# Recurrence gates with both matrices of a 64-feature block side by side

## The edit

A pair of feature tiles (n, n+1) is now done in four matmuls over 64 rows each. The weight rows of one block carry both of its matrices side by side, 128 columns: r gate then i gate for the first block of a tile, i gate then r gate for the second. The first blocks of both tiles go to one bank, the second blocks to another, and the matmuls alternate between the two row halves of TensorE. ScalarE reads each block's gates by itself: per tile four sigmoids over 64 partitions instead of two over 128, and the i gate moves between partition halves on the way (its bias is stored with the halves swapped). The recurrence's exponentials and tanhs move from ahead of unit 4's tanh to behind it. The weight tensor is half as large.

```diff
@@ -288,7 +288,7 @@
     k.c_p = k.place("c_p", [P, 4, 3 * P])
     k.place("c_rl_rest", [P, 512])
     k.c_gel = k.place("c_gel", [P, KD, S])
-    k.c_rgw = k.place("c_rgw", [P, 2, KD, P])
+    k.c_rgw = k.place("c_rgw", [P, 2, KD, P])[:, 0, :, :]
     k.c_g0 = k.place("c_g0", [P, KD, S])
     k.c_ikw = k.place("c_ikw", [P, NT, ID + IH])
     columns = k.place("c_columns", [P, sum(n for _, n in COLUMNS_C)])
@@ -885,10 +885,14 @@
 
 
 def pe_recurrence_gates(k, i, n):
-    bank = pe_small_bank(k, i)
-    k.T.matmul(bank[:, 0:S], k.c_rgw[:, 0, n, :], k.c_xc[:, n, :], start=True, stop=True, skip_group_check=True)
-    k.T.matmul(bank[:, S:2 * S], k.c_rgw[:, 1, n, :], k.c_xc[:, n, :], start=False, stop=True,
-               skip_group_check=True).then_inc(k.s["small_mm"], 1)
+
+    banks = [pe_small_bank(k, i + r) for r in range(2)]
+    for c in range(2):
+        for r, bank in enumerate(banks):
+            m = k.T.matmul(bank[:, c * S:(c + 1) * S], k.c_rgw[half_rows(r), n + c, :], k.c_xc[half_rows(r), n + c, :], start=c == 0,
+                           stop=True, skip_group_check=True)
+            if c:
+                m.then_inc(k.s["small_mm"], 1)
 
 
 def pe_attention_scores(k, g):
@@ -1019,7 +1023,7 @@
             if n == 2:
                 T.wait_ge(s["c_conv"], 4)
                 T.wait_ge(s["rgw_in"], 16)
-            for c in range(4 * (n - 2), 4 * (n - 2) + 4):
+            for c in range(4 * (n - 2), 4 * (n - 2) + 4, 2):
                 pe_recurrence_gates(k, 16 + c, c)
         if n < 2:
             T.wait_ge(s["c_conv"], n + 1)
@@ -1444,17 +1448,8 @@
             for hd in range(4 * n, 4 * n + 4):
                 act_index_scores(k, 8 + hd, hd)
         elif n < 4:
-            for c in range(4 * (n - 2), 4 * (n - 2) + 4):
+            for c in range(4 * (n - 2), 4 * (n - 2) + 4, 2):
                 act_recurrence_gates(k, 16 + c, c)
-        elif n == 4:
-            A.wait_ge(s["small_read"], 24)
-            A.wait_ge(s["ix_acc"], IH)
-            for c in range(KD):
-                m = A.activation(k.c_aa[:, c, :], k.c_rr[:, c, :], ACT.Exp, scale=k.c_nlam8[:, c:c + 1])
-            m.then_inc(s["rec_exp"], 1)
-            A.wait_ge(s["rec_exp"], 1)
-            for c in range(KD):
-                k.a_own.mark(A.activation(k.c_rr[:, c, :], k.c_rr[:, c, :], ACT.Tanh, scale=k.c_hlam8[:, c:c + 1]))
         elif n == 5:
             k.a_own.wait()
             A.activation(k.c_rr[:, :, :], k.c_rr[:, :, :], ACT.Sqrt).then_inc(s["rec_root"], 1)
@@ -1476,6 +1471,15 @@
                 m = A.activation((k.c_g0, k.c_g1)[half][:, t0 + c, :], bank[:, c * S:(c + 1) * S], ACT.Tanh, scale=0.5,
                                  bias=vec["gate_b_2"][:, 8 * half + t0 + c:8 * half + t0 + c + 1])
             m.then_inc(s["g_tanh"], 1)
+        if n == 4:
+            A.wait_ge(s["small_read"], 24)
+            A.wait_ge(s["ix_acc"], IH)
+            for c in range(KD):
+                m = A.activation(k.c_aa[:, c, :], k.c_rr[:, c, :], ACT.Exp, scale=k.c_nlam8[:, c:c + 1])
+            m.then_inc(s["rec_exp"], 1)
+            A.wait_ge(s["rec_exp"], 1)
+            for c in range(KD):
+                k.a_own.mark(A.activation(k.c_rr[:, c, :], k.c_rr[:, c, :], ACT.Tanh, scale=k.c_hlam8[:, c:c + 1]))
         if n >= 8 and n % 2 == 0:
             act_attention_pT(k, (n - 8) // 2)
         if attending:
@@ -1524,10 +1528,15 @@
 
 
 def act_recurrence_gates(k, i, n):
-    A, s, bank = k.A, k.s, k.ps[:, 4 + i % 4, :]
-    A.wait_ge(s["small_mm"], i - 1)
-    A.activation(k.c_rr[:, n, :], bank[:, 0:S], ACT.Sigmoid, bias=k.vec["rg_ba_2"][:, n:n + 1])
-    A.activation(k.c_ig[:, n, :], bank[:, S:2 * S], ACT.Sigmoid, bias=k.vec["rg_bx_2"][:, n:n + 1]).then_inc(s["small_read"], 1)
+    A, s = k.A, k.s
+    for r in range(2):
+        A.wait_ge(s["small_mm"], i + r - 1)
+        own, other, bank = half_rows(r), half_rows(1 - r), k.ps[:, 4 + (i + r) % 4, :]
+        for c in range(2):
+            out = bank[:, c * S:(c + 1) * S]
+            A.activation(k.c_rr[own, n + c, :], out[own, :], ACT.Sigmoid, bias=k.vec["rg_ba_2"][own, n + c:n + c + 1])
+            m = A.activation(k.c_ig[own, n + c, :], out[other, :], ACT.Sigmoid, bias=k.vec["rg_bx_2"][other, n + c:n + c + 1])
+        m.then_inc(s["small_read"], 1)
 
 
 def head_scale(k, g):
@@ -2391,15 +2400,13 @@
     out["conv_w_2"] = np.ascontiguousarray(out["conv_w_2"][0].reshape(4, KD, P).transpose(2, 0, 1)).reshape(P, 4 * KD)
     norms = [np.tile(out.pop(n)[0], 2) for n in ("q_norm_w_2", "k_norm_w_2", "idx_k_norm_w_2")]
     out["head_norms"] = np.ascontiguousarray(np.stack(norms, 1))
+    out["rg_bx_2"] = np.concatenate([out["rg_bx_2"][64:], out["rg_bx_2"][:64]], 0)
     out["columns"] = np.ascontiguousarray(np.concatenate([out.pop(name) for name, _ in COLUMNS_C], 1))
 
     wa, wx = out.pop("rg_wa_2")[0], out.pop("rg_wx_2")[0]
-    rg = np.zeros((P, 2, KD, P), wa.dtype)
-    for n, w in enumerate((wa, wx)):
-        for half in range(2):
-            rows = slice(64 * half, 64 * half + 64)
-            rg[rows, n, :, rows] = w[half::2].transpose(1, 0, 2)
-    out["rg_w"] = rg.reshape(P, -1)
+    pairs = ((wa[0::2], wx[0::2]), (wx[1::2], wa[1::2]))
+    rg = np.concatenate([np.concatenate(p, 2).transpose(1, 0, 2) for p in pairs], 0)
+    out["rg_w"] = np.ascontiguousarray(rg).reshape(P, -1)
     return out
 
 
```

More of the change, by code:

```diff
@@ L1346, in act_attention_output @@
     act_dma(k, "kw_in", k.c_kw_raw[:, :, :].rearrange("p k n -> p (k n)"), d["w_ikw"])
-    act_dma(k, "rgw_in", k.c_rgw[:, :, :, :].rearrange("p a k n -> p (a k n)"), d["rg_w"])
+    act_dma(k, "rgw_in", k.c_rgw[:, :, :].rearrange("p k n -> p (k n)"), d["rg_w"])
     act_hi(k, U_BOUT + 6 + AHEAD)
```

## What the kernel has to compute

```python
def block_diag_linear(x, w, b):      # w: 16 blocks of 64 x 64
    xb = x.reshape(x.shape[:-1] + (16, 64))
    y = jnp.einsum('btnd,nde->btne', xb, w)
    return y.reshape(x.shape) + b

def rg_lru(x, wa, ba, wx, bx, lam):
    r = jax.nn.sigmoid(block_diag_linear(x, wa, ba))
    i = jax.nn.sigmoid(block_diag_linear(x, wx, bx))
    log_a = -8.0 * r * jax.nn.softplus(-lam)
    a = jnp.exp(log_a)
    u = jnp.sqrt(-jnp.expm1(2.0 * log_a)) * (i * x)
    # h_t = a_t * h_(t-1) + u_t over the 256 tokens
```

## The kernel as it stood

| | |
|---|---|
| time, median of 3 runs | 870.85 us (870.79 to 871.14) |
| profiled execution, its own time | 871.64 us |
| its span | 870.1 us |
| TensorE busy | 865.6 us, 99% |
| VectorE busy | 604.2 us, 69% |
| ScalarE busy | 485.5 us, 56% |
| GpSimd busy | 101.6 us, 12% |
| chain that ended last | 98% TensorE |
| granted TensorE clock, whole span | 1.0 of full speed |

### Its profile

One profiled execution on the slowest core, in us unless ns is written; L12 is line 12 of the kernel. 1 busy time (PEld: TensorE's weight loads), 2 busy tenths in 40 slices (PEclk: granted clock), 3 DMA queues, 4 the chain that ended last, 5 costly groups with the idle time before them and its releaser, 6 DMA issues.

```text
span 870.1 us, 13537 instructions
## 1 busy us (share of the span) xinstructions
PE 865.6 (99%) x5639; PEld 781.5 (90%) x5639; DVE 604.2 (69%) x885; ACT 485.5 (56%) x678; POOL 101.6 (12%) x50
## 2 busy tenths in 40 slices
PE   9999999999999999999999999999999999999998
PEld 8898898888999999999888999999999888888887
DVE  5976666559687777778578688788966676664442
ACT  6555445443656666666437667997744555553330
POOL 0110101000000000000000000225000045551000
PEclk9999999999999999999999999999999999999999
DMA  9844554653554444455564555333446555555520
GB/s 345 325 162 188 193 195 169 227 170 109 191 189 131 156 154 154 156 197 188 176 252 165 186 189 188 103 127 111 146 168 218 195 192 194 186 184 199 194 86 24
DMA packets 24829, 154.05 MB, mean 177 GB/s; under 512 B 3136, under 2 KB 3776, under 8 KB 8640
## 3 DMA queue, kind: packets, MB, share of 16 engines
q1 hardware_dynamic: 23024, 148.71, 48.3%
q10 hardware_dynamic: 1584, 3.96, 1.4%
q0 software_dynamic: 160, 0.52, 0.1%
HBM read 152.13 MB, written 1.05 MB: 176 GB/s over the span
## 4 chain that ended last, share of the span: by engine, by line
PE 98%; DMA 1%; SPq 0%; ACT 0%; issue 0%; DVE 0%; ACTq 0%
PE ps L415 26%; PE ps L417 26%; PE ps L416 26%; PE ps L506 6%; PE ps L509 3%; DMA a_first<-in_k_part 1%; PE ps L559 1%; PE ps L522 1%; PE ps L560 1%; PE ps L741 1%; PE ps L566 1%; PE ps L907 1%; PE ps L935 1%; PE ps L638 1%; PE ps L751 1%; PE ps L924 1%
## 5 line engine op out<-in xcount | busy, mean ns | idle before, releaser
L1596 DVE TENSOR_TENSOR w_lo_ring<-w_raw,w_hi_ring 128x2048 fp32r<-128x2048 f32 (+2 forms) x143 | 312.1, 2191 | 144.9 <-ACT w_hi_ring L1110 144.6
L1110 ACT ACTIVATE w_hi_ring<-w_raw 128x2048 fp32r<-128x2048 f32 (+2 forms) x143 | 260.2, 1827 | 110.4 <-PE ps L417 104.9
L415 PE MATMUL ps<-xT_hi,w_hi_ring 128*128 128x256 f32 x512 | 145.6, 284 | 0.0
L416 PE MATMUL ps<-xT_lo,w_hi_ring 128*128 128x256 f32 x512 | 143.4, 280 | 0.0
L417 PE MATMUL ps<-xT_hi,w_lo_ring 128*128 128x256 f32 x512 | 143.2, 280 | 0.0
L415 PEld LDWEIGHTS ps<-xT_hi,w_hi_ring 128*128 128x128 f32 x512 | 96.6, 189 | 0.8
L416 PEld LDWEIGHTS ps<-xT_lo,w_hi_ring 128*128 128x128 f32 x512 | 96.7, 189 | 0.2
L417 PEld LDWEIGHTS ps<-xT_hi,w_lo_ring 128*128 128x128 f32 x512 | 96.6, 189 | 0.0
L415 PE MATMUL ps<-w_hi_ring,xT_hi 128*128 128x512 f32 (+1 forms) x224 | 86.7, 387 | 0.0
L417 PE MATMUL ps<-w_hi_ring,xT_lo 128*128 128x512 f32 (+1 forms) x224 | 86.0, 384 | 0.0
L416 PE MATMUL ps<-w_lo_ring,xT_hi 128*128 128x512 f32 (+1 forms) x224 | 85.9, 384 | 0.0
(11 more groups left out here) (359 smaller groups left out, 1811.3 us busy)
## 6 DMA issues: line engine op xcount, KB each, us to landing
w_raw<-in_a_w_in SPq DMA_DIRECT2D x21, 1024.0 KB, 4.9
w_raw<-in_w_ff_in SPq DMA_DIRECT2D x16, 1024.0 KB, 4.7
w_raw<-in_w_ff_out SPq DMA_DIRECT2D x16, 1024.0 KB, 4.8
w_raw<-in_b_w_uq SPq DMA_DIRECT2D x16, 576.0 KB, 4.5
w_raw<-in_a_w_out SPq DMA_DIRECT2D x8, 1024.0 KB, 4.9
w_raw<-in_b_w_gate SPq DMA_DIRECT2D x8, 1024.0 KB, 4.8
w_raw<-in_kv_w_up SPq DMA_DIRECT2D x8, 1024.0 KB, 4.8
w_raw<-in_b_w_out SPq DMA_DIRECT2D x8, 1024.0 KB, 5.0
```

Of the source, the lines that this page charges most:

```text
L415: k.T.matmul(out, lh, rh, start=start, stop=False, skip_group_check=True)
L416: k.T.matmul(out, lh, rl, start=False, stop=False, skip_group_check=True)
L1110: k.A.activation(k.hi[:, in_slot(u)], k.raw[u % RING][:, 0:size(u)], ACT.Copy).then_inc(k.s["w_hi"], 1)
L1596: k.V.tensor_tensor(k.lo[:, in_slot(u)], k.raw[u % RING][:, 0:size(u)], k.hi[:, in_slot(u)].bitcast(F32), ALU.subtract).then_inc(k.s["w_lo ...
```

## Forecast, written ahead of the run

TensorE, busy 99% of the span, was taken as the bound. ScalarE's added 5.75 us, less two vanished waits of 1.01 us, left 3.7 us of delay, starting unit 7 some 3.6 us later: 874.4 us, range 872.4 to 876.8.

## On the chip

The kernel now needs 1.1% more time.

The changed kernel takes 880.78 us (median of 4 executions, 880.32 to 881.47), the kernel before 870.97 us on the same chip (870.79 to 871.14): a ratio of 1.0112, 95% interval 1.0100 to 1.0124. It is 9.8 us slower. The other executions of the changed kernel had spans of 879.0 to 880.2 us. By their own times the two profiled executions are 881.07 - 871.64 = 9.4 us apart: 0.5 us of that lies outside the spans, and the other 0.4 us to the 9.8 is that neither was its kernel's median.

A forecast was written before the change was run, and what follows sets the result against it.

The forecast's parts named there:

- the mechanism and the side: ScalarE's extra sigmoids delay unit 5's tanh by 3.7 us and so unit 7; slower, chance 0.84.
- both idle waits: ScalarE's waits for TensorE before the third and fourth gelu, 1.01 us each, were to vanish.
- the saving of the matmuls: Gate matmuls on TensorE, half the rows side by side: 1.5 us less per group, 3 us over both.
- the size of the sigmoids: ScalarE, sixteen sigmoids instead of eight: 8 x 0.36 = 2.9 us more per group, 5.75 us in all.
- the forecast rise: Whole kernel: unit 7 starts some 3.6 us later than before and nothing after gives this back.
- how long TensorE stands still: Ahead of unit 7: TensorE, 1.3 us early, waits about 5 us for the bank unit 5's tanh frees.
- the late banks: Banks that sixteen sigmoids free late make TensorE wait, taking part of its saving; no separate size given.
- a fall of the granted clock: TensorE after the 5 us standstill: a lower clock would push the time up; no size or separate chance given.
- The strongest way to the other side: Half-partition sigmoids follow each other in half the time, no delay, matmuls leave their 3 us: 868 us; faster, chance 0.09.

## Afterwards

### Why the prediction was wrong, and where it was right

**The main cause.** ScalarE works through a fixed list, and its part up to the tanh of unit 5 grew by 7.5 us. That tanh frees the PSUM bank of unit 7, the next block of matmuls that TensorE can't start without it. Each of the two groups of gates was eight sigmoids over 128 partitions in 3.05 us and became sixteen over 64 partitions in 7.75 us, 4.7 us more; two idle waits of 1.01 us each absorbed the rest: 2 x (4.7 - 1.0) = 7.4. Unit 7 started at 585.34 instead of 577.86 us. With the half-row matmuls kept, but sigmoids over all 128 partitions and the recurrence's sums (its exponentials and tanhs) in their old place, the kernel took 869.42 us, 0.15% less than before (interval 0.05 to 0.25%). With the old full-row matmuls and the sigmoids halved (and the sums moved) it took 879.23 us, against 880.78 of the full change.

**Right: the mechanism and the side.** The prediction said that half the partitions make a sigmoid no cheaper, that both idle waits vanish, that the wait for unit 5's tanh eats what TensorE saves, and that nothing gives the time back; all of this is in the trace. VectorE and GpSimd shifted with ScalarE: VectorE's scan of the recurrence starts at 593.56 instead of 586.30, GpSimd's product ahead of it at 583.21 instead of 575.73. The prediction put the saving of the matmuls at 1.5 us a group, and 1.3 came. The Trainium skill, "TensorEngine Tiling (Array Packing)", section Overview, gives up to 2x for a contraction of at most 64 rows; the trace stays within that, with 1.93 us for the first group against 3.27, 1.7 times as fast.

**Wrong: the size of the sigmoids, the step that failed.** The prediction put eight more sigmoids at the old distance of starts, 8 x 0.36 = 2.9 us a group; the cost was 4.7. It had compared durations (0.465 us over 64 partitions, 0.47 over 128), which are equal, and taken the distances to be equal too. In the changed order every sigmoid changes the input half or the output half of the partitions against the one before, and then it starts only when that one has ended, 0.48 to 0.50 us after its start. This makes 1.8 us a group, 3.6 us in all of the 5.3 us by which the forecast rise (3.6) fell short of that of the spans (8.9); the clock, below, is 1.4 of the rest. The row behind the 0.465 us held the warning: its two activations, which write different halves, start at 523.3 and 523.8, and in the unrounded timeline 0.47 us apart, not 0.36.

The traces show the part of the order by itself: with the same sixteen sigmoids, but the r gates of a bank together and then its i gates, a group took 6.8 us; with all four of a bank in one half, 6.3 us. The kernel times, 879.35 and 877.80 us, lean the same way, the first of them within the noise of the changed kernel's 880.78. The larger part of the cost is that there are sixteen: an estimated 5.8 us without any change of half (16 x 0.36) against 3.05. The Trainium skill, "ScalarE: Activation LUTs", section Rules for kernel authors, budgets about 0.3 us an activation and 0.83 ns an element, from which 256 elements come to an estimated 0.51 us. The trace shows 0.48 to 0.50 us between starts where nothing overlaps and 0.36 where it does, and the measured number decides.

**Right by luck: how long TensorE stands still.** The prediction had it 1.3 us early ahead of unit 7 and idle for about 5 us; it idled for 4.4. But it came 3.0 us late, not early (the last matmul of unit 6 started at 580.67 instead of 577.71), and unit 7's bank was late by 7.5 us, not 3.7. The two misses nearly cancel. The prediction let the late banks take part of TensorE's saving; in fact sixteen slow sigmoids held it for 2.7 us in the middle of the second group of gates, and it then ran at a granted clock of 0.65 over 553.1 to 558 us. This did not lengthen the kernel, because ScalarE's list was later still.

**Not priced: the clock.** The prediction named a fall of the granted clock as an upward risk and added nothing for it. After the standstill of 4.4 us the granted clock was 0.59 over 584.5 to 588 us, TensorE starting its matmuls at 1.2 GHz instead of 2.4, and unit 7 took 7.24 us instead of 5.85: 1.4 us more. The Trainium skill, "TensorE: Matmul & The Clock Gate", Part 1, says that the clock follows how busy the engine has been; the trace agrees. 7.5 + 1.4 = 8.9 us is the difference of the profiled spans (879.0 and 870.1). The median times are 9.8 us apart; the last 0.9 us is half time outside the spans and half the choice of executions, and is not traced further.

**The strongest way to the other side,** sigmoids following each other in half the time, is ruled out: 0.48 us and not 0.18.

**The moved sums.** In the changed kernel their place made no difference that was measured: back ahead of unit 4's tanh, 880.39 us against 880.78. With ScalarE short of time both orders have the same work ahead of unit 5's tanh. It matters once the sigmoids are cheap: with the sums behind unit 4's tanh ScalarE waited 2.55 us for unit 4, TensorE then 3.2 us, and the kernel took 874.64 instead of 869.42 us.

**Why even the good part brings so little.** The half-row matmuls save TensorE 2 x 1.34 = 2.7 us, but unit 7 can start only when ScalarE's list allows. That list had just 2 x 1.01 us of waiting in it, and shortened from 35.5 to 33.55 us; the kernel gained 1.2 us in the medians and 2.4 in the profiled spans, of which 0.5 was there before the stretch began. Whether the smaller weight tensor has a share in this is not shown.

### What to carry to other kernels

Before work is moved onto an engine that is "only" 56% busy, find the next bank or buffer that it must free and count its slack there: here 0.06 us lay between the end of ScalarE's tanh and the start of unit 7, and 2 us of waits further up. Price extra instructions by the distance between starts in a row that does the same thing, halves and order included, not by a duration; the kernel before had such a row, two activations over 64 partitions that wrote different halves, in 0.94 us together, so 0.47 us apart. Keep activations that use the same partitions next to each other (here worth 0.95 us for sixteen, 7.75 against 6.8), and an engine's filler work in front of the wait that it fills.

### What the runs showed of the hardware that was not expected

- ScalarE overlaps an activation of 256 columns with the one before (starts 0.36 us apart, each lasting 0.47) only if both use the same half of the partitions for input and the same for output. Changing either one makes the distance 0.47 to 0.50 us. This was seen with sigmoids from PSUM to SBUF, and for the output half alone also with two copies (0.47 us). Over 64 partitions the overlap is as good as over 128, and input and output may lie in different halves.
- TensorE's granted clock fell after standstills of 1.9 us (0.77 over 553 to 560 us, in the run with the r gates together), 2.7, 3.1 and 4.3 to 4.7 us, and not after one of 1.4 us (all four sigmoids of a bank in one half). After one of 3.2 us it stayed at 1.0 in the profiled execution of one kernel, while the five other executions of that kernel averaged 0.996 to 0.998; their spans were 0.8 to 2.5 us longer (871.7 to 873.4 against 870.9 us). That it was this wait that cost them the time is likely but not shown, for only one execution has a trace.
- A lower clock can fill a later wait: with the sums back ahead of unit 4's tanh TensorE stood still 3.1 us ahead of unit 6 instead of 4.4 ahead of unit 7, unit 6 ran slow, unit 7 then had nothing to wait for, and the time stayed the same (880.39 against 880.78 us).
